# S5 mixer of a four-layer diffusion backbone: eight groups' block scans on GpSimd, a pair of modulation panels in the next feed-forward, another order at the entry and the first gate

## The chip, the cores and the metric

One core of a Trainium2 chip. The metric is the device time of one execution in microseconds, the median of several. Lower is better.

## What is computed

The reference takes 256 latent tokens and 256 context tokens of width 1024 through four layers. Layer i has a token mixer (0: latent attention, 1: Hyena, 2: S5, 3: FNet) and then a SwiGLU feed-forward. Each sub-layer is wrapped in RMS norms and in shifts, scales and gates from a conditioning vector ("modulation", `silu(c) @ mod_w[i] + mod_b[i]`). The part in question is layer 2:

```python
def s5_scan(u, lam_bar, b_bar, h0, reverse):
    bu = jnp.einsum('bngc,gsc->bngs', u.astype(jnp.complex64), b_bar)
    a = jnp.broadcast_to(lam_bar, bu.shape)
    a_cum, xs = lax.associative_scan(_lin_rec, (a, bu), axis=1, reverse=reverse)
    return xs if h0 is None else xs + a_cum * h0[:, None]
...
    def glu(y, dtype):
        g = jax.nn.gelu(y.astype(dtype), approximate=False)
        a, b = jnp.split(g @ w_glu + b_glu, 2, axis=-1)
        return a * jax.nn.sigmoid(b)
```

There are 64 groups of 16 channels, 64 complex states per group, two directions; the context is scanned first and its last state starts the latents' scan.

## The kernel before

Everything is fp32. A large product is made of three products of rounded parts: each weight panel of 1 MB (1024 x 256) is fetched by SyncE (SP) into a ring of two slots, ScalarE rounds it to `w_hi` in two halves (L889), VectorE makes the remainder `w_lo` in two halves (L896), and TensorE multiplies hi by hi, hi by lo and lo by hi (L935 to L937). A ring slot is refilled when its second remainder half is done. `p0` is the number of S5's first weight panel in the list of all; SP works through that list, and `mods.refill(sp, p)` issues the fetches of modulation panels whose place is at most p.

Modulation: 24 units (layer, which of six vectors) of four panels each, 1 MB a panel, in a ring of two. `mods.place(key, n, before)` gives the next n panels to a place in the program and says where in SP's order the later fetches go. A panel is 8 matmuls in the trace's 16 instructions (L402); a finished unit is moved by ScalarE (L413), turned by two transposes on TensorE (L377) and gets its bias on VectorE (L423).

The S5 mixer, in the order of its work. (1) Entry: tokens go from `h` to `u` by small DMAs, half from SP and half from GpSimd. TensorE, in `tensor`, injects four groups at a time into one of two banks (`inject`, L2708), the bank is moved to SBUF (`move_injected`, L2716: steps 0 to 3 on VectorE, the rest on ScalarE), TensorE turns it (`turn_states`, L2727), and ScalarE writes it into `e` (two copies of 64 partitions; the helper's line in the trace is L2776). There are 16 such steps. VectorE meanwhile copies the table of powers (`tab`, L2537) and from it the factors (`lab`, in a PSUM bank, L2540 to L2543; `signed`, in SBUF, L2546). The semaphore `placed` counts all of VectorE's and ScalarE's moves, `e_moved` the copies into `e`, and `moved(n)` says which count of `placed` stands for move n.

(2) Scans: a latent and context sequence is 8 blocks of 8 chunks. `inside` (L2557 to L2560) runs within the blocks, seven iterations of four dependent instructions, on groups 0 to 15, 16 to 31 and 32 to 63, all on VectorE. `across` (L2630 to L2633) joins the block ends and `carries` (L2638 to L2648) adds them; groups 0 to 31 do these on GpSimd, groups 32 to 63 on VectorE. GpSimd waits for VectorE's 56th step; VectorE's carries wait for GpSimd's, as they share scratch. That scratch lies in the weight ring, so the panels of `w_glu` are fetched after VectorE's last step.

(3) Output: TensorE adds Toeplitz products (L2746), modulation panels ("turned", "states", "late"), and the products of states with output weights for each half (L2760); the results are collected (ScalarE, L2776; VectorE, L2682), turned (L2770), get the skip term (L2585), GELU (L2818), and are rounded and split (L2613, L2621). (4) Gate: `Gated` multiplies by eight panels of `w_glu`; panels 2j and 2j+1 give chunks 2j and 2j+1 of the value and of the gate; ScalarE's sigmoid (L2835) and VectorE's product (L2601) free the banks for the panel after the next. The join (`Join`) then updates the residual and normalises.

## Time and profile before

| | us |
|---|---|
| median of 3 runs | 2127.68 (2125.67 to 2129.32) |
| the profiled execution | 2128.39 |
| its span, first to last instruction | 2126.6 |
| mean granted TensorE clock | 0.982 |
| busy: PE / DVE / ACT / POOL | 2023.1 / 1229.8 / 890.6 / 166.4 |

PE is TensorE, DVE VectorE, ACT ScalarE, POOL GpSimd. All times of rows are microseconds from the start of the span. Busy times of engines overlap; a stage is limited by the wait that ends last in it. The S5 mixer lies at about 1496 to 1637 us, its feed-forward follows.

### The profile page before, as it was taken

What the parts mean: (1) busy time and instruction counts of PE and PEld (TensorE: products, weight loads), DVE (VectorE), ACT (ScalarE), POOL (GpSimd) and SP (SyncE); (2) the same over time, 40 slices, a digit from 0 to 9 for tenths busy, and PEclk for the clock granted to TensorE, in tenths of its full rate; (3) what the DMA queues carried; (4) which work ended last, traced back from release to release, by engine and by line L of the source; (5) the groups of instructions that cost most, each with busy time, mean ns of one, the idle gap of its engine ahead of it and who ended that gap; (6) DMA issues with size and microseconds to landing.
All of it is one profiled execution on the core that took longest, in us unless ns stands there. A gap on an engine that the chain in (4) does not pass through costs nothing.

```text
span 2126.6 us, 32366 instructions
## 1 busy us (share of the span) xinstructions
PE 2023.1 (95%) x13489; PEld 1619.7 (76%) x13489; DVE 1229.8 (58%) x2055; ACT 890.6 (42%) x1469; POOL 166.4 (8%) x255
## 2 busy tenths in 40 slices
PE   6999999999999989999999999999668999999998
PEld 4775566777777767776768888887357999789997
DVE  5232553555656647667664665764986645656454
ACT  3432334433332354214454433334645544545444
POOL 0000100102101101001000210021230000000000
PEclk9999999999999999999999999999989999999999
DMA  8434441446444556443333443343984655434552
GB/s 309 161 115 161 143 149 48 157 158 193 165 173 170 188 163 213 159 158 129 100 104 115 122 146 102 124 134 98 338 320 164 213 183 185 160 109 142 184 181 100
DMA packets 227247, 342.18 MB, mean 161 GB/s; under 512 B 9591, under 2 KB 190626, under 8 KB 224861
## 3 DMA queue, kind: packets, MB, share of 16 engines
q1 hardware_dynamic: 216064, 310.27, 42.3%
q0 software_dynamic: 10320, 29.58, 4.8%
q8 instruction: 107, 1.75, 0.3%
q10 hardware_dynamic: 716, 0.26, 0.0%
q14 instruction: 40, 0.32, 0.0%
HBM read 317.66 MB, written 24.51 MB: 161 GB/s over the span
## 4 chain that ended last, share of the span: by engine, by line
PE 87%; DVE 6%; ACT 2%; DMA 2%; POOL 1%; issue 1%; SPq 1%; ACTq 0%; DVEq 0%; POOLq 0%
PE bank L935 25%; PE bank L936 23%; PE bank L937 23%; PE bank L402 3%; PE bank L1850 1%; PE bank L1419 1%; PE bank L2214 1%; PE bank L631 1%; DMA ring<-mla_w_in 1%; PE bank L621 1%; PE bank L2092 1%; DVE arena L701 1%; PE bank L1393 1%; PE bank L1809 1%; PE bank L2892 1%
## 5 line engine op out<-in xcount | busy, mean ns | idle before, releaser
L935 PE MATMUL bank<-h_hi,w_hi 128*128 128x512 f32 (+1 forms) x1480 | 510.8, 345 | 10.9 <-DVE h_lo L705 6.1
L937 PE MATMUL bank<-h_hi,w_lo 128*128 128x512 f32 (+1 forms) x1480 | 504.2, 341 | 0.0
L936 PE MATMUL bank<-h_lo,w_hi 128*128 128x512 f32 (+1 forms) x1480 | 504.1, 341 | 0.0
L896 DVE TENSOR_TENSOR w_lo<-ring,w_hi 128x1024 fp32r<-128x1024 f32 (+1 forms) x282 | 323.7, 1187 | 300.2 <-ACT w_hi L889 300.1
L889 ACT ACTIVATE w_hi<-ring 128x1024 fp32r<-128x1024 f32 (+1 forms) x282 | 274.4, 1019 | 115.1 <-PE bank L937 106.4
L935 PEld LDWEIGHTS bank<-h_hi,w_hi 128*128 128x128 f32 x1480 | 282.5, 191 | 48.1 <-DVE h_lo L705 8.4
L937 PEld LDWEIGHTS bank<-h_hi,w_lo 128*128 128x128 f32 x1480 | 282.3, 191 | 32.2 <-issue 0.2
L936 PEld LDWEIGHTS bank<-h_lo,w_hi 128*128 128x128 f32 x1480 | 282.6, 191 | 29.5 <-issue 0.2
L935 PE MATMUL bank<-g_hi,w_hi 128*128 128x512 f32 (+1 forms) x704 | 241.2, 343 | 0.0
L936 PE MATMUL bank<-g_lo,w_hi 128*128 128x512 f32 (+1 forms) x704 | 237.0, 337 | 0.0
L937 PE MATMUL bank<-g_hi,w_lo 128*128 128x512 f32 (+1 forms) x704 | 236.7, 336 | 0.0
L935 PEld LDWEIGHTS bank<-g_hi,w_hi 128*128 128x128 f32 x704 | 133.5, 190 | 23.5 <-issue 9.5
L1138 ACT ACTIVATE g_hi<-arena 128x512 fp32r<-128x512 f32 (+1 forms) x88 | 45.9, 525 | 239.5 <-DVE arena L1163 239.5
L937 PEld LDWEIGHTS bank<-g_hi,w_lo 128*128 128x128 f32 x704 | 133.5, 190 | 14.3
L936 PEld LDWEIGHTS bank<-g_lo,w_hi 128*128 128x128 f32 x704 | 133.6, 190 | 12.8
L1132 ACT ACTIVATE arena<-bank 128x512 f32<-128x512 f32 (+1 forms) x88 | 42.8, 491 | 187.8 <-PE bank L937 186.2
L1163 DVE TENSOR_TENSOR arena<-arena,bank 128x512 f32<-128x512 f32 (+1 forms) x88 | 48.2, 552 | 118.8 <-PE bank L937 116.9
L402 PE MATMUL bank<-mod_ring,silu_c 128*32 128x256 f32 x1408 | 97.0, 398 | 10.3 <-DMA mod_ring<-mod_w 10.3
L935 PE MATMUL bank<-h_hi,hy_w_hi 128*128 128x512 f32 x192 | 76.9, 400 | 2.6 <-DVE h_lo L705 2.6
L402 PEld LDWEIGHTS bank<-mod_ring,silu_c 128*32 128x32 f32 x1408 | 38.6, 112 | 50.5 <-issue 20.2
L937 PE MATMUL bank<-h_hi,hy_w_lo 128*128 128x512 f32 x192 | 75.5, 393 | 0.0
L936 PE MATMUL bank<-h_lo,hy_w_hi 128*128 128x512 f32 x192 | 75.4, 393 | 0.0
(390 smaller groups left out, 3178.3 us busy)
## 6 DMA issues: line engine op xcount, KB each, us to landing
ring<-ffn_w SPq DMA_DIRECT2D x120, 1024.0 KB, 5.1
mod_ring<-mod_w SPq DMA_DIRECT2D x88, 1024.0 KB, 7.0
ring<-ffn_w SPq DMA_DIRECT2D x16, 768.0 KB, 4.7
ring<-hy_w_in SPq DMA_DIRECT2D x12, 1024.0 KB, 5.2
arena<-mod_w SPq DMA_DIRECT2D x8, 1024.0 KB, 17.8
s_in_weights<-arena POOLq DMA_DIRECT2D x32, 256.0 KB, 3.1
s_out_weights<-arena POOLq DMA_DIRECT2D x16, 512.0 KB, 3.4
arena<-s_in_weights SPq DMA_DIRECT2D x8, 1024.0 KB, 7.5
```

The lines of the kernel that those rows point to most:

```text
L402: last = nc.tensor.matmul(MODB[32 * g:32 * g + 32, 0:256], silu_c[:, k, :], self.slot(m)[:, kk, 256 * g:256 * g + 256], start=(k == 0), st ...
L621: last = nc.tensor.matmul(bank[5][32 * g:32 * g + 32, 0:P], ones[:, :], SQ[:, c, g * P:(g + 1) * P], start=(c == 0), stop=(c == KD - 1))
L631: last = nc.tensor.matmul(bank[4][32 * g:32 * g + 32, 0:2 * P], ones[:, :], self.zx[:, c % 2, g, :, :].rearrange("p z t -> p (z t)"), star ...
L701: nc.vector.tensor_tensor(SQ[:, k, 0:n], x[:, k, 0:n], bank[4][:, 0:n], ALU.mult).then_inc(x_normed, 1)
L889: nc.scalar.activation(self.hi[:, i % SPLIT, a:b], self.w.slot(i)[:, a:b], ACT.Copy).then_inc(w_rounded, 1)
L896: last = unit.tensor_tensor(self.lo[:, i % SPLIT, c:c + w], self.w.slot(i)[:, c:c + w], self.hi[:, i % SPLIT, c:c + w].bitcast(F32), ALU.s ...
L935: nc.tensor.matmul(o, w[0], v[0], start=first, stop=False)
L936: nc.tensor.matmul(o, w[0], v[1], start=False, stop=False)
L937: return nc.tensor.matmul(o, w[1], v[0], start=False, stop=last)
L1132: nc.scalar.activation(self.silus[:, q, 0:n], self.out(i, q)[:, 0:n], ACT.Silu).then_inc(ffn_silu, 1)
L1138: nc.scalar.activation(g_hi[:, c + q, 0:n], self.silus[:, q, 0:n], ACT.Copy).then_inc(ffn_g_rounded, 1)
L1163: nc.vector.tensor_tensor(self.silus[:, q, 0:n], self.silus[:, q, 0:n], self.out(i, q)[:, 0:n], ALU.mult).then_inc(ffn_product, 1)
```

## The change

Four things, all around S5. `keep_busy` issues 64 transposes ahead of the first injection. At the entry, moves 2 and 3 stand among the table copies, move 4 goes to VectorE. GpSimd does `inside` for groups 0 to 7 with a copy of the factors in SBUF (`early`), and VectorE's first slice is groups 8 to 15. In the gate, VectorE does the second half of panel 0's remainder ahead of the second skip product; ScalarE loads the sigmoid's table ahead of panel 2's rounding, and chunk 0's sigmoid and product stand between the two halves of panel 2. The place "turns" is gone; its two panels are done after products 6 and 12 of layer 2's feed-forward (through the numbering, each later place takes panels two lower), and the pair of fetches that stood ahead of VectorE's last step stands ahead of w_glu's panel 7.

```diff
+        def keep_busy(pe, dst, n):
+            for _ in range(n):
+                nc.tensor.transpose(dst[:, 0:P], ident[:, :], ident[:, :])
...
-            PARTS = ((slice(0, 16), slice(16, 32)), (slice(32, 64),))
+            EARLY = slice(0, 8)
+            PARTS = ((slice(8, 16), slice(16, 32)), (slice(32, 64),))
+            INSIDE = 4 * (BLK - 1)
...
+                pool.wait_ge(self.placed, 2 + 8 + 1 + 8 + 1 + 4)
+                pool.wait_ge(self.e_moved, 2 * self.EARLY.stop // 4)
+                scratch = self.raw.rearrange("p i s g -> p (i s g)")
+                self.inside(nc.gpsimd, self.EARLY, [self.early[:, a] for a in range(2)], scratch[:, 0:P], scratch[:, P:2 * P], then)
+                pool.wait_ge(self.e_moved, 2 * self.NB)
+                pool.wait_ge(self.step, self.SCAN[0])
...
-                mods.place((self, "late"), 2, p0 + 0.4)
-                mods.place((self, "turns"), 2, p0 + 7)
+                mods.place((self, "late"), 2, p0 + 7)
...
-                mods.refill(sp, p0 + 0.4)
                 sp.wait_ge(self.step, sum(self.SCAN))
...
+                self.move_injected(dve, V.tensor_copy, 2)
+                dve.wait_ge(self.placed, 3 + 8)
                 for a, slot in ((0, 0), (2, BLK - 1)):
...
+                self.move_injected(dve, V.tensor_copy, 3)
+                dve.wait_ge(self.placed, 4 + 16)
                 for a in range(2):
+                    V.tensor_copy(self.early[:, a], self.lab[:, a, self.EARLY]).then_inc(self.placed, 1)
                     V.tensor_copy(self.signed[:, a], self.lab[:, 2 + a, 0:32]).then_inc(self.placed, 1)
-                for n in range(2, 4):
-                    self.move_injected(dve, V.tensor_copy, n)
+                self.move_injected(dve, V.tensor_copy, 4)
...
-                dve.wait_ge(self.carried, self.ACROSS + self.CARRIES)
+                dve.wait_ge(self.carried, self.INSIDE + self.ACROSS + self.CARRIES)
...
-                        self.up.split.remain(dve, 0, 0)
+                        for half in range(2):
+                            self.up.split.remain(dve, 0, half)
...
-                mods.vector(dve, (self, "turns"))
-                self.up.split.remain(dve, 0, 1)
                 self.split_values(dve, 1)
...
                 for c in range(KD):
-                    if c % 2 == 0:
+                    if c == 0:
+                        self.up.split.remain(dve, SPLIT, 0)
+                    elif c % 2 == 0:
                         self.up.split.ahead(self.up.split.remain, dve, c)
                     dve.wait_ge(self.gate, c + 1)
...
-                    if c % 2:
+                    if c == 0:
+                        self.up.split.remain(dve, SPLIT, 1)
+                    elif c % 2:
...
-                return n + 1 + (18 if n >= 2 else 0)
+                return n + 1 + (0, 0, 8, 16)[n] if n < 4 else n + 1 + 20
...
             def tensor(self, pe):
+                keep_busy(pe, bank[self.INJECT[1]], 64)
...
-                    if hf:
-                        mods.tensor(pe, (self, "turns"))
...
-                    if n == 3:
-                        act.wait_ge(self.placed, self.moved(3))
-                    if 3 <= n < self.NB - 1:
+                    if n == 4:
+                        act.wait_ge(self.placed, self.moved(4))
+                    if 4 <= n < self.NB - 1:
                         self.move_injected(act, copy, n + 1)
...
-                mods.scalar(act, (self, "turns"))
+                preload(ACT.Sigmoid)
...
-        TICKS = {0: lambda i: int(i % 3 > 0 and i < 33), 1: lambda i: 0, 2: lambda i: 0, 3: lambda i: 0}
+        TICKS = {0: lambda i: int(i % 3 > 0 and i < 33), 1: lambda i: 0, 2: lambda i: int(i in (6, 12)), 3: lambda i: 0}
```

ScalarE's half of the gate is changed in the same way as VectorE's (`round` for `remain`), and its waits on `carried` are raised by `INSIDE`. The body of `inside` is the old one with the engine, the factors and the scratch as arguments.

## Rows read from the trace of the kernel before

**Rows 1.** The page: shares of the chain that ended last, by engine.
```profile
PE 87%; DVE 6%; ACT 2%; DMA 2%; POOL 1%; issue 1%; SPq 1%; ACTq 0%; DVEq 0%; POOLq 0%
```

**Rows 2.** Windows: stretch, its length, busy PE, PEld, DVE, ACT, POOL, clock, DMA share, GB/s.
```profile
1493.00:1501.60 8.60, 0.02 (x5) 0.00 (x1) 8.60 (x15) 7.01 (x10) 3.81 (x8) 0.76 0.80 253
1501.60:1504.00 2.40, 2.40 (x12) 1.45 (x14) 2.40 (x5) 1.89 (x3) 0.59 (x2) 0.50 0.74 170
...
1650.00:1800.00 150.00, 149.96 (x1245) 149.75 (x1245) 82.00 (x114) 72.54 (x107) 0.00 (x0) 1.00 0.58 191
```

**Rows 3.** Timeline of DVE, entry: start, busy, instruction, count, idle before and its releaser.
```profile
1504.77 1.28 DVE L2716 COPY ring<-bank 128x512 f32<-128x512 f32 x2
1505.97 1.18 DVE L2537 COPY ring<-ring 128x128 f32<-128x128 f32 x8
...
1508.34 0.36 DVE L2546 COPY ring<-bank 128x64 f32<-128x64 f32 x2
...
1512.99 0.43 DVE L2557 TENSOR_TENSOR bank<-bank,arena 128x256 f32<-128x256 f32 x1 [3.11 <-ACT arena L2776]
```

**Rows 4.** Timeline of PE, entry.
```profile
1501.60 3.29 PE L2708 MATMUL bank<-arena 128*64 128x256 f32 x16 [8.58 <-DMA arena<-h_sb]
...
1507.70 1.08 PE L2708 MATMUL bank<-arena 128*64 128x256 f32 x8
```

**Rows 5.** Timeline of ACT, its last two pairs of copies into `e`.
```profile
1530.62 2.43 ACT L2776 ACTIVATE arena<-bank 64x512 f32<-64x512 f32 x4
```

**Rows 6.** Timeline of DVE, first steps of groups 32 to 63, of across, of carries.
```profile
1536.97 0.70 DVE L2557 TENSOR_TENSOR bank<-bank,arena 128x512 f32<-128x512 f32 x1
...
1556.42 0.27 DVE L2630 TENSOR_TENSOR bank<-bank,arena 128x64 f32<-128x64 f32 x1
...
1564.51 0.23 DVE L2638 COPY arena<-arena 128x64 f32<-128x64 f32 x1 [0.79 <-POOL arena L2648]
```

**Rows 7.** Timeline of POOL, first step of across, first of carries, last of carries.
```profile
1537.08 0.35 POOL L2630 TENSOR_TENSOR ring<-ring,arena 128x64 f32<-128x64 f32 x1 [28.09 <-DVE arena L2560]
...
1548.13 0.31 POOL L2638 COPY arena<-arena 128x64 f32<-128x64 f32 x1
...
1562.31 2.10 POOL L2648 TENSOR_TENSOR arena<-arena,ring 128x896 f32<-128x896 f32 x1
```

**Rows 8.** Timelines of ACT, DVE and PE, from the collected output to panel 2.
```profile
1579.12 2.00 ACT L889 ACTIVATE s_w<-ring 128x1024 fp32r<-128x1024 f32 x2 [0.80 <-DMA ring<-s_w_glu]
...
1592.39 2.01 ACT L889 ACTIVATE s_w<-ring 128x1024 fp32r<-128x1024 f32 x2 [4.93 <-DMA ring<-s_w_glu]
1594.42 1.28 ACT L2835 ACT_TABLE_LOAD   x1
...
1582.15 2.16 DVE L2585 SCALAR_TENSOR_TENSOR arena<-h_sb,vec,bank 128x128 f32<-128x128 f32 x8 [0.72 <-PE bank L2770]
...
1584.31 1.22 DVE L896 TENSOR_TENSOR s_w<-ring,s_w 128x1024 fp32r<-128x1024 f32 x1
...
1585.91 0.39 PE L935 MATMUL bank<-s_y_hi,s_w 128*128 128x256 f32 x1 [0.94 <-DVE s_y_lo L2621]
...
1597.31 0.39 PE L935 MATMUL bank<-s_y_hi,s_w 128*128 128x256 f32 x1 [2.51 <-DVE arena L2601]
```

**Rows 9.** Timeline of PE: eight transposes, the place "turns", a panel in the mid join.
```profile
1573.29 1.09 PE L2770 MATMUL bank<-ident,arena 128*128 128x128 f32 x8 [1.80 <-ACT arena L2776]
...
1578.75 1.93 PE L402 MATMUL bank<-mod_ring,silu_c 128*32 128x256 f32 x32
...
1643.67 1.93 PE L402 MATMUL bank<-mod_ring,silu_c 128*32 128x256 f32 x16
```

**Rows 10.** The page's groups: the 88 modulation panels from the ring, 16 instructions each.
```profile
L402 PE MATMUL bank<-mod_ring,silu_c 128*32 128x256 f32 x1408 | 97.0, 398 | 10.3 <-DMA mod_ring<-mod_w 10.3
```

**Rows 11.** Line L2514 from 1545 to 1555: issues of the last output weights, time to landing.
```profile
L2514 SPq DMA_DIRECT2D arena<-s_out_weights x4: 432/432/468, 1549.9 to 1551.3; - x4
...
DMA to landing us min/median/max: 11.5/14.5/18.3
```

More of the change, by code:

```diff
@@ L2421, in gpsimd @@
                     self.tokens(pool, 1, qt)
-                pool.wait_ge(self.e_moved, 2 * self.NB)
-                pool.wait_ge(self.step, self.SCAN[0])
                 steps = [0]
@@ L2453, in __init__ @@
                 self.signed = spare[:, 2048 + 896:2048 + 1024].rearrange("p (a g r) -> p a g r", a=2, r=2)
+                self.early = spare[:, 2048 + 864:2048 + 896].rearrange("p (a g r) -> p a g r", a=2, r=2)
                 self.rows = self.t0.rearrange("p (a n) -> p a n", a=2)
@@ L2537, in vector @@
                         V.tensor_copy(dst, src).then_inc(self.placed, 1)
-                dve.wait_ge(self.placed, 2 + 8)
+                self.move_injected(dve, V.tensor_copy, 2)
+                dve.wait_ge(self.placed, 3 + 8)
                 for a, slot in ((0, 0), (2, BLK - 1)):
@@ L2564, in vector @@
                         dve.wait_ge(self.e_moved, 2 * gs.stop // 4)
-                        inside(gs)
+                        self.inside(V, gs, [self.lab[:, a, gs] for a in range(2)], self.scaled, self.t1, scan)
                 gs = slice(32, 64)
                 self.across(V, gs, self.scaled[:, 0:64], self.t1[:, 0:64], (self.lab[:, 2, gs], self.lab[:, 3, gs]), scan)
-                dve.wait_ge(self.carried, self.ACROSS + self.CARRIES)
+                dve.wait_ge(self.carried, self.INSIDE + self.ACROSS + self.CARRIES)
                 self.carries(V, slice(32, 64), self.t0, self.t1, scan)
@@ L2622, in split_value, with inside @@
                                         ALU.subtract).then_inc(mix_split, 1)
+            def inside(self, unit, gs, factors, ta, tb, scan):
+                n, blocks = gs.stop - gs.start, 2 * CH // BLK
+                wide = [f.unsqueeze(3).unsqueeze(4).to_broadcast([P, n, 2, 2, blocks // 2]) for f in factors]
+                ta, tb = (v[:, 0:n * 2 * blocks].rearrange("p (g r a b) -> p g r a b", r=2, a=2, b=blocks // 2) for v in (ta, tb))
+                for i in range(1, BLK):
+                    prev, cur = self.e[:, gs, :, :, i - 1, :], self.e[:, gs, :, :, i, :]
+                    scan(unit.tensor_tensor(ta, wide[0], prev, ALU.mult), False)
+                    scan(unit.tensor_tensor(tb[:, :, ::-1], wide[1], prev, ALU.mult))
+                    scan(unit.tensor_tensor(ta, ta, tb, ALU.add))
+                    scan(unit.tensor_tensor(cur, cur, ta, ALU.add))
             def across(self, unit, gs, ta, tb, factors, scan):
@@ L2789, in scalar @@
                     mods.scalar(act, (self, key))
-                act.wait_ge(self.carried, self.ACROSS + self.CARRIES - 4)
+                act.wait_ge(self.carried, self.INSIDE + self.ACROSS + self.CARRIES - 4)
                 self.block_ends(copy, 0, self.s_moved)
@@ L2794, in scalar @@
                 self.backward(copy, 0, self.s_moved, (0,))
-                act.wait_ge(self.carried, self.ACROSS + self.CARRIES)
+                act.wait_ge(self.carried, self.INSIDE + self.ACROSS + self.CARRIES)
                 self.forward(copy, 0, self.s_moved, (1,))
@@ L2829, in scalar @@
                 for c in range(KD):
-                    if c % 2 == 0:
+                    if c == 0:
+                        self.up.split.round(act, SPLIT, 0)
+                    elif c % 2 == 0:
                         self.up.split.ahead(self.up.split.round, act, c)
@@ L2836, in scalar @@
                                          bias=vcol("s5_b_glu", KD + c)).then_inc(self.gate, 1)
-                    if c % 2:
+                    if c == 0:
+                        self.up.split.round(act, SPLIT, 1)
+                    elif c % 2:
                         self.up.split.ahead(self.up.split.round, act, c)
```

12 lines of the change are left out of this document (removed).

## The prediction

> **What bounds the kernel now.** I read the shares of the chain first. They say that TensorE sets the end nearly everywhere: 87% of the span is PE, 6% DVE, 1% POOL [rows 1]. From 1650 to 1800 us, in the feed-forward of layer 2, PE is busy 149.96 of 150 us at a granted clock of 1.00 [rows 2]. So work put there costs its full length. The S5 mixer is the exception: from 1504.8 to 1597.3 us the timelines show a relay of other engines. I read them in the order of the relay.
>
> First, entry. DVE leaves the join at 1504.77, moves two injected banks, copies the tables and labels, and then idles 3.11 us until ScalarE has delivered the first 16 groups at 1512.99 [rows 3]. Second, scans. DVE never stops from 1512.99 to the end of its scan across blocks. GpSimd starts at 1537.08, once DVE has done groups 0 to 31, and finishes 27.3 us later. DVE then has waited 0.79 us for it and starts its own carries at 1564.51 [rows 6, 7]. DVE and GpSimd are thus within 0.8 us of each other, and both hang on DVE's first 56 steps. Third, gate. Call T the end of DVE's carries, 1573.70 (the release of the weight ring; 9.19 us after 1564.51). Panel 0 of w_glu lands at T+5.42; panel 2 can be fetched only after the second half of panel 0 has been split, at T+11.83 (1584.31 plus 1.22), and is rounded from T+18.69; then come a table load, the sigmoid and the gate product, and PE, idle for 2.51 us, goes on at T+23.61 [rows 8]. From there it is paced by itself.
>
> **Part 1, entry.** Move 2 is put ahead of the labels, move 3 ahead of the early and signed copies, and move 4 goes from ScalarE to DVE. With a move at 0.64, a table block at 1.18 (until 1507.15), eight labels 1.15 and a pair of copies 0.27 [rows 3], DVE now runs: move 2 at 1507.25 (its injection has just ended), labels to 1509.1, move 3 to 1509.75, four copies to 1510.35, move 4 at 1510.45 to 1511.1. PE's injection 3 ends at 1508.7 [rows 4], so it turns bank 2 then, where it had to wait for a move that DVE began only at 1508.61, injects 4, and turns bank 3 at 1510.3 to 1510.9 (eight transposes take 1.09 [rows 9], four about 0.6; eight injections 1.0). ScalarE, rid of one move, then writes groups 12 to 15 in 1.2 us: 1512.2. DVE starts at 1512.25 instead of 1512.99: **0.75 us gained**, 0.3 to 0.9. ScalarE's last group, done at 1533.05 before [rows 5], comes at about 1532.3.
>
> **Part 2, fewer groups on DVE.** Its first slice shrinks from 16 groups to 8. Fourteen iterations at 16 groups took 1536.97 less 1512.99 = 23.98, so 1.71 each; seven at 32 groups took 19.45, so 2.78 each [rows 3, 6]. The slope (1.07 per 256 columns) gives 1.18 for 128 columns; a line from the 64-column iteration of the scan across (7.3 us for seven, 1.05 each) gives 1.27. I take 1.23, so 8.6 us instead of 12.0: **3.4 gained**, 3.0 to 3.7. DVE's 56 steps end at 1512.25+8.6+12.0 = 1532.85, and ScalarE's last group is there in time by half a microsecond.
>
> GpSimd has to do the eight groups in the meantime. Its 28 steps of 64 columns took 11.05, 0.395 each, and a step of 896 columns 2.10 [rows 7]; on the line, 128 columns cost 0.53 at most, 0.51 on the mean, so 28 take 14.4 us. It starts when the early labels are there, 1510.4, and ends near 1525, with 8 us to spare: cost nothing. The point from which it counts is 22.4 us (0.80 a step). Everything behind moves with the 56 steps: GpSimd starts at 1532.95, ends 27.33 later at 1560.3, DVE's carries follow. **Parts 1 and 2: 4.15.** T becomes 1569.55. What is late next: the last output panel (issued at 1551.3, landing 18.3 us later, at 1569.6 [rows 11]) is needed at T+1.05 = 1570.6, so a margin of 1 us and no more. The two modulation panels that leave this place were behind it in the same queue, and their going does not bring it earlier.
>
> **Part 3, the filler.** 64 transposes go ahead of the first injection, into an idle time of 8.58 us that begins at 1493.0 [rows 4]. A block of eight took 1.09, of which the steady pitch is about 0.11 to 0.13 [rows 9]; 64 take 7.0 to 8.3, and end by 1501.3. The idle stretch has a clock of 0.76, the first injections 0.50: 16 instructions in 3.29 us where 8 take 1.08 at full clock [rows 2, 4]. Held at 1.00 they would end 1.1 us sooner, at 1503.8. That is worth nothing, since DVE comes for the first bank at 1504.77 [rows 3]. Upper end of the cost: in the next join one modulation panel of 16 instructions takes 1.93 where at full clock two of them do [rows 9]; at that ratio of 2 the 64 would take 14 to 16 us. The stretch begins at full clock with PE just out of work, so I take the low end. The Trainium skill, "TensorE: Matmul & The Clock Gate", Part 1, says that the throttled clock is the default and that work releases it; by that the filler keeps 1.00, and the trace agrees in that the clock is 0.50 after the idle time.
>
> **Part 4, the gate.** PE loses two modulation panels (1.93 us [rows 9]) ahead of the last transposes, which end at T+6.6, and ScalarE has rounded both halves of panel 0 by T+7.42. DVE does both halves of the remainder (T+6.5 to T+8.87) ahead of the skip product, which so starts at T+8.9 instead of T+8.45 and ends at T+11.05. The first new y_lo follows 0.4 later: PE resumes at T+11.5 (before, T+12.21). Panel 0's rest is 24 products, 2.87 us; panel 1's first remainder is ready at T+14.5, and PE does panel 1 in 5.85 us, to **T+20.4**. Meanwhile panel 2 is asked for at T+8.87 and rounded from T+15.7 (the same 6.86 us of transit [rows 8]). The table load of 1.28 goes under that transit. First half rounded T+16.7, its remainder T+18.05; sigmoid of chunk 0 at T+17.55, since PE ends that chunk at T+17.45; gate product to T+19.15; second remainder T+20.35. All before PE wants it. PE starts panel 2 at T+20.4 instead of T+23.61: **3.2 gained**. What is late next: panel 3's first remainder, about T+25.9 against PE's T+26.25; 0.35 us of margin. Bounds: 1.5 (a landing 1.7 late) to 3.6.
>
> **Part 5, what is given back.** The pair of panels is now done at products 6 and 12 of layer 2's feed-forward. 88 panels took 97.0 us [rows 10], 1.10 each, and PE is full there: **2.2 lost**, 1.9 (twice 0.97) to 2.5. Nothing covers it. Their fetches stand in SP's queue ahead of weight panels 11 and 17 of that feed-forward; each is 1 MB where the DMA is busy 0.58, and the wait for it is over by then. The pair left at 0.4 goes ahead of w_glu panel 7, where a pair was before. Third, the turn of unit 21 moves with the numbering into the mid join, in front of a panel (1643.67, 1.93 us) that ends just as DVE's reciprocal does: two transposes at half clock, **0.5 lost**, 0 to 0.6. The move of unit 22 on ScalarE and a 0.17 us bias on DVE hide beside PE's products.
>
> **Sum.** 2128.39 (the profiled execution: span 2126.6 and 1.8 around it) − 4.15 − 3.2 + 2.2 + 0.5 = 2123.7. That execution is 0.7 above the median of 2127.68, so 2123.0. The bounds of the parts, combined so that not all fall on one side, give 2121.5 to 2124.8.
>
> **Rivals.** (a) *The gate gains only part.* If panel 2 or 3 comes late, or DVE's cross product, which stands ahead of panel 3's remainder, waits for ScalarE, PE stalls again. For it: margins of 0.35 us. Against it: the landings seen are steady. With none of the 3.2 the time is 2126.2; with half, 2124.6. (b) *The scan does not shorten.* GpSimd over 0.80 a step, or DVE slowed beside it, or the output panel later than T+1. Against: DVE's 512-column step costs only what its slope from 256 columns says while GpSimd runs beside it [rows 6, 7]. With only 1 of the 4.15 left the time is 2126.2. The Trainium skill, "SBUF — State Buffer", Who interferes with whom, says that a DVE instruction with two SBUF inputs and a GpSimd instruction that reads SBUF block each other; here each DVE step takes one operand from a PSUM bank, so by that rule too nothing blocks. (c) *The moved work is hidden*, or costs less than the average panel, and the turn is free: 2.7 less, 2120.3. Against: PE is full. (d) *The filler becomes the wait, and the kernel is slower.* PE's first injection must begin by about 1503.6 to serve DVE at 1504.77. Each 1 us beyond it costs 1 us; the gain is gone when 64 transposes last 15.3 us (0.24 each), and at 18 us (0.28, a cold transpose with its weight load) the time is 2130.5. For it: the clock is down at 0.76 on the mean of that stretch. Against: it fell while PE was idle. (e) *No effect*: the parts cancel more fully than I have them, 2126 to 2128.
>
> **Chances.** Forecast 0.57; (a) 0.15; (b) and (e) 0.10; (c) 0.12; (d) 0.06. The predicted time is 2123.0. The range that leaves out (d) and the ends of (b), (c) and (e) is 2120.5 to 2126.8. A measurement of this kernel tells a change from none from about 0.2%, 4.3 us, so from 2123.4 down. Over half of the forecast's own spread and all of (c) lie below it: faster 0.49. The rest of the forecast, (a), (b), (e): same 0.43. Slower 0.08, (d) and a little for what I don't see.
>
> **What would show it.** In the changed profile: DVE's scans begin 0.7 us earlier against the join, and their first slice takes 8.6 us; GpSimd's inside pass ends before the 56th step; DVE's carries begin 8.1 us after the end of the last slice, as now; PE idles under 0.3 us between panels 1 and 2 of the gate; the table load lies under the transit; the modulation panels add 1.1 us each in the feed-forward; the filler ends before the tokens land. It is wrong if PE's first injection starts after 1503.6, if the gap ahead of panel 2 stays, or if a new wait for the output weights follows T.

## The result, and the profile after

The changed kernel takes 2118.71 us (median of 5, 2116.40 to 2120.69) against 2128.06 for the kernel before (5 executions, 2125.67 to 2129.32). The ratio is 0.9954, interval [0.9941, 0.9967]: faster. The forecast was 2123.0 with a range from 2120.5 to 2126.8, so the time lies below the range. Both kernels were timed again later. Over 15 executions the changed kernel's mean is 2120.0 (2116.4 to 2123.3), over 107 later ones the kernel before has 2127.9 (2122.8 to 2132.6): the difference of the means is 7.8 us, give or take 1.0. So the first five executions flattered the change by about 1.5 us, and some 3 us more than the forecast remain. The mean of 15, 2120.0, lies below the range too, by 0.5.

The chain of the profiled execution (2118.71; span 2116.9; clock 0.987) has the same shares as [rows 1]:

```profile
PE 87%; DVE 6%; DMA 2%; ACT 2%; POOL 1%; issue 1%; SPq 1%; ACTq 0%; DVEq 0%; POOLq 0%
```

**Entry.** Windows of after, as [rows 2], over the same stretch (length; busy PE, PEld, DVE, ACT, POOL; clock; DMA share; GB/s), then its timeline of PE:

```profile
1493.00:1501.60 8.60, 7.53 (x72) 6.97 (x64) 8.60 (x16) 7.08 (x10) 3.42 (x7) 1.00 0.81 265
1501.60:1504.00 2.40, 1.88 (x16) 1.06 (x16) 2.40 (x5) 1.70 (x4) 0.77 (x2) 1.00 0.78 181
```

```profile
1493.32 7.21 PE L533 MATMUL bank<-ident 128*128 128x128 f32 x64
1502.12 1.95 PE L2724 MATMUL bank<-arena 128*64 128x256 f32 x16 [1.59 <-DMA arena<-h_sb]
```

The 64 transposes take 7.21 us and end at 1500.5, before the tokens land. The granted clock, 0.76 and 0.50 there before, is 1.00, and the first 16 injections take 1.95 instead of 3.29 [rows 4]. DVE comes for the first bank at 1505.14, long after them, so nothing is won by it, as forecast.

Timeline of DVE in after, as [rows 3] and [rows 6]:

```profile
1505.14 1.28 DVE L2732 COPY ring<-bank 128x512 f32<-128x512 f32 x2
...
1510.80 0.69 DVE L2732 COPY ring<-bank 128x512 f32<-128x512 f32 x1 [0.23 <-PE bank L2724]
1512.61 0.30 DVE L2635 TENSOR_TENSOR bank<-bank,arena 128x128 f32<-128x128 f32 x1 [1.13 <-ACT arena L2792]
...
1520.85 0.43 DVE L2635 TENSOR_TENSOR bank<-bank,arena 128x256 f32<-128x256 f32 x1
...
1532.81 0.70 DVE L2635 TENSOR_TENSOR bank<-bank,arena 128x512 f32<-128x512 f32 x1
...
1560.35 0.23 DVE L2654 COPY arena<-arena 128x64 f32<-128x64 f32 x1 [0.83 <-POOL arena L2664]
```

From DVE's first move to its first scan it is 7.47 us, where it was 8.22: the forecast 0.75. The first slice takes 1520.85 less 1512.61, 8.24 us, 1.18 an iteration (8.6 forecast, 12.0 before). Carries begin 0.83 us after they could, as before. Timeline of POOL in after, first and last inside step, first step of across, last of carries:

```profile
1510.66 0.40 POOL L2635 TENSOR_TENSOR ring<-ring,arena 128x128 f32<-128x128 f32 x1 [1.30 <-DVE ring L2561]
...
1523.57 0.46 POOL L2638 TENSOR_TENSOR arena<-arena,ring 128x128 f32<-128x128 f32 x1
1532.95 0.35 POOL L2646 TENSOR_TENSOR ring<-ring,arena 128x64 f32<-128x64 f32 x1 [8.92 <-DVE arena L2638]
...
1558.15 2.10 POOL L2664 TENSOR_TENSOR arena<-arena,ring 128x896 f32<-128x896 f32 x1
```

GpSimd's 28 steps take 13.4 us, 0.48 each (14.4 forecast), and then it waits 8.92 us for DVE: hidden. The cost beside it is nil: DVE's 256-column step that starts at 1520.85 with GpSimd at work takes 0.43, and the same step took 0.43 before with GpSimd idle [rows 3]. The Trainium skill, "SBUF — State Buffer", Who interferes with whom, makes the shared port pair the only place where the two can block each other; that the times are equal agrees.

**Gate.** T, the end of DVE's carries, is 1569.51. Timelines of ACT and of PE in after, as [rows 8]:

```profile
1574.99 2.00 ACT L894 ACTIVATE s_w<-ring 128x1024 fp32r<-128x1024 f32 x2 [0.83 <-DMA ring<-s_w_glu]
...
1583.68 1.28 ACT L475 ACT_TABLE_LOAD   x1
```

```profile
1577.45 0.35 PE L940 MATMUL bank<-s_y_hi,s_w 128*128 128x256 f32 x1 [1.20 <-DVE s_w L901]
...
1580.89 0.39 PE L940 MATMUL bank<-s_y_hi,s_w 128*128 128x256 f32 x1 [0.34 <-DVE s_y_lo L2625]
...
1589.88 0.28 PE L940 MATMUL bank<-s_y_hi,s_w 128*128 128x256 f32 x1
```

Panel 0 lands at T+5.48, PE resumes at T+11.38 (forecast T+11.5), the table load lies under the transit of panel 2, and PE begins that panel without a gap at 1589.88, T+20.37 (forecast T+20.4).

So the S5 steps came out as worked. The surplus is behind them. Here is the kernel cut at seven instructions of PE and DVE, each length the difference of two starts of the timelines. "Join" is from the gate's end to the first product of the feed-forward, "layer 3" from FNet's first channel product to the first output transpose; its code isn't touched.

| us | start | start to T | T to panel 2 | gate | join | feed-forward | post join | layer 3 |
|---|---|---|---|---|---|---|---|---|
| before | 1504.8 | 68.90 | 23.64 | 37.89 | 13.72 | 200.41 | 5.89 | 262.71 |
| after | 1505.1 | 64.37 | 20.37 | 37.78 | 13.13 | 202.03 | 5.62 | 259.82 |
| forecast of the difference | 0 | −4.15 | −3.2 | 0 | +0.5 | +2.2 | 0 | 0 |

Of the 9.7 us between the spans, 4.53 and 3.27 are the scans and the gate. The feed-forward gives back 1.62, not 2.2; the join is 0.59 shorter where I had it 0.5 longer; layer 3 is 2.89 shorter for no reason that the diff holds. That is what the experiments are for.

### The profile page after: what moved, and what is told of

Same layout as the page of the kernel before. It is cut to its first block, busy times and chain, and to the rows that moved or that the text cites. A ratio compares the mean times of both kernels' runs of the same rounds, so it can differ in the third digit from the quotient of the medians.

```text
span 2116.9 us, 32526 instructions
## 1 busy us (share of the span) xinstructions
PE 2023.9 (96%) x13553; PEld 1621.6 (77%) x13553; DVE 1226.7 (58%) x2058; ACT 889.9 (42%) x1469; POOL 178.2 (8%) x283
## 4 chain that ended last, share of the span: by engine, by line
PE 87%; DVE 6%; DMA 2%; ACT 2%; POOL 1%; issue 1%; SPq 1%; ACTq 0%; DVEq 0%; POOLq 0%
PE bank L940 25%; PE bank L941 23%; PE bank L942 23%; PE bank L402 3%; PE bank L1855 1%; PE bank L1424 1%; PE bank L2219 1%; DMA ring<-mla_w_in 1%; PE bank L636 1%; PE bank L626 1%; DMA ring<-ffn_w 1%; PE bank L2097 1%; PE bank L1398 1%; DVE arena L706 1%; PE bank L1814 1%
## 5 line engine op out<-in xcount | busy, mean ns | idle before, releaser
L940 PE MATMUL bank<-h_hi,w_hi 128*128 128x512 f32 (+1 forms) x1480 | 510.1, 345 | 11.8 <-DVE h_lo L710 6.9
L402 PE MATMUL bank<-mod_ring,silu_c 128*32 128x256 f32 x1408 | 96.4, 396 | 11.5 <-DMA mod_ring<-mod_w 11.5
```

The costliest lines, as they stand in the source:

```text
L402: last = nc.tensor.matmul(MODB[32 * g:32 * g + 32, 0:256], silu_c[:, k, :], self.slot(m)[:, kk, 256 * g:256 * g + 256], start=(k == 0), st ...
L940: nc.tensor.matmul(o, w[0], v[0], start=first, stop=False)
```

## The experiments

There are sixteen runs. Each time below is a median, its ratio to the kernel before on the same chip beside it. In all, theory A is that the surplus is stretches at the half clock that come and go with the execution or with the point in time at which idle times lie; theory B is that the changed work makes it.

**Parts undone, one at a time, in the changed kernel.** No filler:

```diff
-                keep_busy(pe, bank[self.INJECT[1]], 64)
```

> The changed kernel without the 64 transposes. Theory A (the filler is worth nothing at its place, since VectorE comes for the first bank later; the surplus of the result over the forecast, about 5 us, is half-clock stretches that fall away later, in the mid join and in layer 3, by where the work comes to lie in time): the first injections run at a granted clock of 0.5 again and take 3.3 us for 16 instructions, VectorE's first move and the end of the S5 carries don't move by more than 0.3 us, and the median is that of the changed kernel within 1.5 us, the later half-clock stretches staying as they are. Theory B (the filler itself keeps the clock up later): the mid join and layer 3 show their old half-clock stretches again, and the median rises by 3 to 5 us.

Measured 2120.94, 0.9965 [0.9953, 0.9977]. Timeline of PE, then of DVE:

```profile
1499.67 3.27 PE L2724 MATMUL bank<-arena 128*64 128x256 f32 x16 [8.79 <-DMA arena<-h_sb]
```

```profile
1510.11 0.30 DVE L2635 TENSOR_TENSOR bank<-bank,arena 128x128 f32<-128x128 f32 x1 [1.12 <-ACT arena L2791]
```

The injections are at half clock again, and DVE's first scan comes 7.48 us after its first move (1502.63), against 7.47 with the filler. The filler is worth nothing there. The total agrees within the scatter with the changed kernel's mean of 2120.0.

The pair of panels back in S5:

```diff
-                mods.place((self, "late"), 2, p0 + 7)
+                mods.place((self, "late"), 2, p0 + 0.4)
+                mods.place((self, "turns"), 2, p0 + 7)
...
-        TICKS = {0: lambda i: int(i % 3 > 0 and i < 33), 1: lambda i: 0, 2: lambda i: int(i in (6, 12)), 3: lambda i: 0}
+        TICKS = {0: lambda i: int(i % 3 > 0 and i < 33), 1: lambda i: 0, 2: lambda i: 0, 3: lambda i: 0}
```

The early fetch and the calls for "turns" on PE, ScalarE and DVE, not shown, are back too.

> The changed kernel with the two modulation panels (and their fetches) back at their old places in the S5 output and none in the feed-forward of layer 2. Theory A (what is moved costs its full length in the feed-forward, 1.1 us a panel, and was hidden in S5, where VectorE now reaches the skip product at T+8.9 anyhow): PE starts panel 2 of the gate no later than 0.3 us after the changed kernel, the feed-forward is 2.2 us shorter, the turn leaves the mid join (0 to 0.6), so the median is 2 to 3 us below the changed kernel, give or take 1.7 us for each half-clock stretch that comes or goes. Theory B (moving them is what brought the surplus): the median is 2 to 5 us above the changed kernel.

Measured 2121.34, 0.9961 [0.9948, 0.9974]: no difference from the changed kernel that could be told. Timeline of ACT:

```profile
1573.86 2.01 ACT L894 ACTIVATE s_w<-ring 128x1024 fp32r<-128x1024 f32 x2 [2.41 <-DMA ring<-s_w_glu]
```

T is 1566.79 here, so panel 0 lands at T+7.07 instead of T+5.48, and panel 2 begins at T+21.97: 1.60 later, where I expected 0.3 at most. The feed-forward is 2.58 shorter in the pair of profiles. Windows over the whole of it, in after and then here, show a granted clock of 1.00 in both, so this is the price of the pair without any share of the clock, 1.29 a panel:

```profile
1640.79:1842.82 202.03, 200.80 (x1683) 194.55 (x1683) 108.73 (x160) 99.57 (x158) 0.00 (x0) 1.00 0.55 184
```

```profile
1640.15:1839.60 199.45, 198.40 (x1651) 193.59 (x1652) 108.50 (x160) 99.66 (x158) 0.00 (x0) 1.00 0.53 172
```

The feed-forward also takes 202.0 with the pair in the profiles with the scan undone and with the gate's order undone and in both of the second form of fillers (all below), and 199.45 without it in that of the kernel before with fillers. I had expected a median 2 to 3 us lower, and that missed: the mean is 2120.0, as in the changed kernel. The move of the panels is thus nearly a null sum: 1.6 won at the gate, 2.6 given back in the feed-forward, and nothing to be told in the executions.

All 16 first groups on DVE again, nothing of `inside` on GpSimd:

```diff
-            PARTS = ((slice(8, 16), slice(16, 32)), (slice(32, 64),))
+            PARTS = ((slice(0, 16), slice(16, 32)), (slice(32, 64),))
...
-                self.inside(nc.gpsimd, self.EARLY, [self.early[:, a] for a in range(2)], scratch[:, 0:P], scratch[:, P:2 * P], then)
```

> The changed kernel with all 16 first groups' block scans on VectorE and none on GpSimd; the rest as changed. Both theories: VectorE's 56 steps and everything to the end of the carries come 3.4 us later (3.3 to 3.5), the gate keeps its 3.2 to 3.4. Theory A: the total rises by 3.4 plus or minus 1.7 for each half-clock stretch that comes or goes in layer 3, so a single number between 1.7 and 6.8, with the mean granted clock telling which. Theory B (layer 3 depends on something other than where the work lies in time): exactly 3.4 within 0.7.

Measured 2124.60, 0.9982 [0.9974, 0.9991]. Timeline of DVE, its first scan:

```profile
1512.37 0.43 DVE L2634 TENSOR_TENSOR bank<-bank,arena 128x256 f32<-128x256 f32 x1 [1.13 <-ACT arena L2791]
```

That is 7.49 after its first move (1504.88): the entry order keeps its gain. Start to T is 68.23, 3.86 more than in the changed kernel, so the scan is worth 3.9 (3.4 forecast) and the entry order 0.7. The executions say 4.4 more on the mean.

The gate's order back:

```diff
-                        for half in range(2):
-                            self.up.split.remain(dve, 0, half)
+                        self.up.split.remain(dve, 0, 0)
...
-                preload(ACT.Sigmoid)
```

Panel 2 is again rounded and split whole ahead of chunk 0's sigmoid and product; those lines are not shown.

> The changed kernel with the old order in the gate (second remainder half of panel 0 behind the skip product, no early table load, panel 2 rounded in one go). Both theories: the gate loses its 3.4 us: PE idles over 2 us ahead of panel 2 again. Since the place 'turns' stays gone, the skip product could start 0.5 us earlier than before, so the loss may be 2.9 to 3.4. Theory A: total up by that plus or minus 1.7 for each half-clock stretch that comes or goes; theory B: exactly that within 0.7.

Measured 2121.76, 0.9971 [0.9959, 0.9983]; T to panel 2 is 21.19, only 0.82 more. A miss: I had expected most of the 3.2 to go. Timeline of ACT:

```profile
1586.03 2.01 ACT L894 ACTIVATE s_w<-ring 128x1024 fp32r<-128x1024 f32 x2 [3.32 <-DMA ring<-s_w_glu]
1588.06 1.28 ACT L2846 ACT_TABLE_LOAD   x1
```

The table load is again behind the rounding, but panel 2 is rounded from T+16.3 and not from T+18.7 [rows 8], as without "turns" everything ahead of it is earlier. So two single undoings cost 1.6 and 0.8, and both together had won 3.3. The next kernel undoes both (the two diffs above):

> The kernel before with the entry order, the filler and GpSimd's inside pass, and neither the moved panels nor the new gate order: the two of them that were undone singly cost 1.6 and 0.8 us between T (end of DVE's carries) and panel 2 of the gate, where both together had won 3.27. If they overlap (each hides part of what the other removes), T to panel 2 is back at 23.6 here, 3.2 more than in the changed kernel. If they add up, it is 20.4 + 1.6 + 0.8 = 22.8. The feed-forward is shorter by 2.2 to 2.6, as with the panels back alone. The whole: 2118.7 + 3.2 - 2.4 = 2119.5 if nothing else moves; by theory A up to 4 more where layer 3's first products fall to half clock.

Measured 2121.18, 0.9971 [0.9959, 0.9982]. Timeline of PE:

```profile
1571.70 1.93 PE L402 MATMUL bank<-mod_ring,silu_c 128*32 128x256 f32 x32
...
1577.25 0.55 PE L940 MATMUL bank<-s_y_hi,s_w 128*128 128x256 f32 x1 [2.59 <-DVE s_w L901]
...
1590.89 0.38 PE L940 MATMUL bank<-s_y_hi,s_w 128*128 128x256 f32 x1 [0.40 <-DVE arena L2604]
```

T to panel 2 is 24.27, 3.9 more. That is also more than the 23.5 to 23.9 of the kernel before: here the first 15 products of the gate come at a pitch of 0.21 us, where they come at 0.12 before, so some of the 3.9 may be the clock's. The two effects overlap even with 3.3 for both: either one alone hides most of the stall, and the effect of one depends on whether the other is there. For the whole that matters little, since this kernel is spared the panels' 2.6 us in the feed-forward; its mean is 2121.3.

**Delays.** If the point in time decides (theory A), a delay with nothing in it must move layer 3. Behind product 20 of layer 2's feed-forward, where PE is full, 16 transposes were put into the kernel before and into the changed one, and 31 into the kernel before in a further run:

```diff
+                    if self.nth == 2 and i == 20:
+                        pe.wait_ge(mod_moved, 23)
+                        keep_busy(pe, MODB, 16)
```

> The kernel before, with 16 transposes (0.11 us each by the profile of after, 64 in 7.2) after product 20 of layer 2's feed-forward, where TensorE is full: a delay of 1.8 us and nothing else. Theory A (the surplus of some 5 us is half-clock stretches that come and go with the point in time at which the short idle times of the joins and of layer 3 lie, whatever work was changed): layer 3, from FNet's first channel product to its first output transpose, may change its length without being touched; it was 262.7 before and 259.8 after, and any length between them is possible here; the whole moves by anything from -2 to +3 us. Theory B (the surplus is made by the changed work itself): layer 3 stays within 0.4 of 262.7 and the whole is 1.8 us longer, 2129.9 against 2128.1.

> The same with 31 transposes, 3.4 us. Theory A: layer 3 again anywhere between 259.8 and 262.7, not the same as with 16; the whole -1 to +5 us. Theory B: layer 3 at 262.7, the whole 3.4 longer, 2131.5.

> The changed kernel with the same 16 transposes at the same place. Theory A: layer 3, 259.8 in the changed kernel, may lose what it had won, up to 262.7: the whole 1.8 to 4.7 longer than the changed kernel. Theory B: layer 3 at 259.8, the whole 1.8 longer, 2120.5.

Measured, as p1, p2 and p3: 2129.45 (1.0013 [1.0004, 1.0022]), 2132.36 (1.0022 [1.0012, 1.0032]) and 2121.79 (0.9976 [0.9966, 0.9985]). On the means that is 1.9, 4.4 and 2.4 longer than the same kernel without, for 1.8, 3.4 and 1.8 us of transposes. Layer 3 was 262.9, 263.0 and 263.7 in the three profiles. A delay costs its length and at most 1 us more, so the place in time by itself isn't what the change gained by; that half of theory A falls. But 263.7 in a changed kernel that had 259.8 left the other half: a draw of each execution.

**The same programs again.**

> The changed kernel unaltered, beside the others of this call, since its 2118.71 rests on 5 executions and a mere delay of 1.8 us gave 2121.8. If that place in time is what it owes its surplus to (theory A), its layer 3 is short again, near 259.8, and the median within 1.5 us of 2118.7. If the five executions were only lucky draws of a scatter that every version shares, the median is 2120 to 2122 and the profile shows layer 3 anywhere from 259.8 to 263.7.

> The changed kernel a third time. Draw: layer 3 at 259.8 to 263.7, median 2119 to 2121. Property: layer 3 below 262.0 and median 2118.5 to 2120.5.

> The kernel before, unaltered, profiled again. Its single profile has joins, feed-forward and layer 3 of 13.7, 200.4 and 262.7 us; the same program may draw others. If the surplus is a draw (the half-clock stretches of a single execution): a profile whose layer 3 is 260 to 262 comes up in one of two. If it is a property of the changed kernel: layer 3 at 262.7 or above in both.

> As the run before it: a further draw of the same program, layer 3 at 260 to 262 if draws decide, at 262.7 or above if not.

Measured: after again, r1 and r2, 2120.00 and 2120.55 (0.9968 [0.9956, 0.9981] and 0.9966 [0.9953, 0.9978]), before again, q1 and q2, 2128.17 and 2128.44 (1.0000 and 1.0002). The profiles differ from one execution of a program to the next:

| us | start | start to T | T to panel 2 | gate | join | feed-forward | post join | layer 3 |
|---|---|---|---|---|---|---|---|---|
| before | 1504.8 | 68.90 | 23.64 | 37.89 | 13.72 | 200.41 | 5.89 | 262.71 |
| q1 | 1504.2 | 68.89 | 23.94 | 37.89 | 14.15 | 201.29 | 5.01 | 262.94 |
| q2 | 1502.8 | 68.89 | 23.51 | 37.88 | 13.25 | 200.69 | 5.01 | 260.79 |
| after | 1505.1 | 64.37 | 20.37 | 37.78 | 13.13 | 202.03 | 5.62 | 259.82 |
| r1 | 1505.1 | 64.48 | 20.25 | 37.78 | 13.36 | 203.72 | 5.01 | 261.73 |
| r2 | 1504.0 | 64.41 | 20.31 | 37.79 | 14.10 | 202.28 | 5.01 | 261.90 |
| mean after less mean before | +0.8 | −4.47 | −3.39 | −0.10 | −0.18 | +1.88 | −0.09 | −1.00 |

The S5 cuts are steady within about 0.4 us. Layer 3 isn't, and its 260.8 comes up in the kernel before too. Where it comes from is seen in the granted clock. Windows of ten microseconds at the start of layer 3's feed-forward, for before, q1, q2, after, r1 and r2 in this order (the second number in brackets counts PE's instructions):

```profile
1918.00:1928.00 10.00, 10.00 (x74) 10.00 (x75) 8.74 (x25) 7.59 (x15) 0.00 (x0) 0.86 0.01 2
```

```profile
1917.00:1927.00 10.00, 10.00 (x62) 10.00 (x63) 8.41 (x25) 7.73 (x15) 0.00 (x0) 0.70 0.00 0
```

```profile
1914.00:1924.00 10.00, 10.00 (x86) 10.00 (x85) 8.74 (x24) 7.34 (x14) 0.00 (x0) 1.00 0.01 2
```

```profile
1910.00:1920.00 10.00, 10.00 (x86) 10.00 (x85) 8.74 (x24) 7.34 (x14) 0.00 (x0) 1.00 0.01 2
```

```profile
1911.00:1921.00 10.00, 9.78 (x69) 9.78 (x70) 8.74 (x26) 7.99 (x16) 0.00 (x0) 0.83 0.01 2
```

```profile
1911.00:1921.00 10.00, 10.00 (x83) 10.00 (x84) 8.74 (x25) 7.76 (x15) 0.00 (x0) 1.00 0.01 2
```

PE is full or nearly so in all of them; at clock 1.00 it gets 83 to 86 instructions done, at 0.70 it gets 62. That feed-forward lasts 193.8 us in q2, after and r2, 195.1 in before, 195.3 in r1 and 196.5 in q1: 1.3 us a step, with the clock. FNet's first 32 products and what hangs on them vary likewise, between 9.7 (after) and 11.8 us (r2). So the 2.89 us of layer 3 between the first two profiles are a draw in which before had three such stretches and after one: the granted clock fell at 1852.5, 1862.8 and 1917.4 in before, and at 1846.3 in after. The expectation "one in two" for q1 and q2 came out so: one of each.

The same is seen in the mid join, in one program. Timeline of PE in after:

```profile
1634.44 1.07 PE L481 MATMUL bank<-r_post,sel 64*128 64x128 f32 x4
1635.44 0.69 PE L377 MATMUL bank<-ident,mod_rows 128*128 128x128 f32 x2
1636.05 1.94 PE L402 MATMUL bank<-mod_ring,silu_c 128*32 128x256 f32 x16
...
1640.79 0.39 PE L940 MATMUL bank<-h_hi,w_hi 128*128 128x256 f32 x1 [1.11 <-DVE h_lo L710]
1641.01 0.28 PE L941 MATMUL bank<-h_lo,w_hi 128*128 128x256 f32 x1
```

and in r1:

```profile
1640.99 0.58 PE L940 MATMUL bank<-h_hi,w_hi 128*128 128x256 f32 x1 [0.26 <-DVE h_lo L710]
1641.37 0.41 PE L941 MATMUL bank<-h_lo,w_hi 128*128 128x256 f32 x1
```

In r1 the first 17 products come at a pitch of 0.21 instead of 0.12 us, and its feed-forward is 203.7 instead of 202.0.

One part of the join is no draw. From the gate's end to the spread at L481 it is 7.32, 7.81 and 7.42 us in the three profiles of before, 6.78, 6.66 and 7.13 in those of after: 0.66 less on the mean. From the spread to the first product it is 6.40, 6.34, 5.83 and 6.35, 6.70, 6.97: 0.48 more, in which the turn lies (forecast 0.5). It costs that only at half clock: where the whole stretch runs at full clock it takes 5.83 both without the turn (the panels back) and with it (the first form of fillers, below). The first number has its reason on ScalarE. Timeline of PE in before, of ACT in before, and of ACT in after:

```profile
1636.04 0.41 PE L621 MATMUL bank<-arena,ones 128*32 128x128 f32 x4 [0.34 <-ACT arena L579]
```

```profile
1633.31 2.01 ACT L889 ACTIVATE w_hi<-ring 128x1024 fp32r<-128x1024 f32 x2 [5.57 <-DMA ring<-ffn_w]
```

```profile
1625.56 2.01 ACT L894 ACTIVATE w_hi<-ring 128x1024 fp32r<-128x1024 f32 x2 [5.29 <-DMA ring<-ffn_w]
```

ScalarE rounds the feed-forward's second panel as it lands, and its squares of the gate's last chunks stand behind. The panel lands 1.89, 1.07 and 1.47 us ahead of the gate's end in before, and 2.10, 2.23 and 2.08 in after, r1 and r2. PE waits for the squares 0.34 to 1.15 us in before, and not at all in after. With the filler or the panels' move undone the lead was 1.11 and 1.44 and the wait was back. But with the panels' move and the gate's order both undone it was 2.18 without a wait, so no single piece is shown to bring the earlier landing. The lead is 1.9 at most in the three profiles of before, p1 and p2, and 2.1 or more in the three of after and p3; why, I can't say.

**Can the draw be forced?** Transposes in the joins' idle times should hold the clock. First form, in the changed kernel, 12 and 5 ahead of the last two cross sums:

```diff
                     c = self.zx_at
+                    if self.n == LAT and self.pre and c >= KD - 2:
+                        mods.wait_read(pe)
+                        keep_busy(pe, SUMS, (12, 5)[c - KD + 2])
```

> The changed kernel with 12 and 5 transposes ahead of TensorE's last two waits for the cross sums in the joins behind layers 2 and 3's mixers and feed-forward, where it idles 1.56 and 0.77 us. Theory A: if half-clock stretches follow from those idle times, the joins' products and the first ones behind them run at full clock, the granted clock rises from 0.987, and 1 to 3 us fall away: 2116 to 2118. Theory B: the joins stay as they are, as DVE sets their end, and the time is 2118.7, or up to 1 us more where a filler runs past its wait.

Measured 2123.30, 0.9979 [0.9970, 0.9988], 3.1 slower than the changed kernel on the means, though the mean clock rose to 0.9865. In FNet's own join there was no idle time at that place, and from the first channel product to the second spread it took 61.9 us, against 60.3 in p3, the changed kernel with the delay, whose first 32 products of FNet take the same 11.8. A filler ahead of a wait that is over is plain work. Second form, by the idle times of the profile of after, in the unused half of a bank:

```diff
+                    if self.n == LAT and self.pre and c == KD - 1:
+                        keep_busy(pe, SUMS[:, 2 * P:], 5)
...
+                    if self.n == LAT:
+                        keep_busy(pe, SUMS[:, 2 * P:], 9)
                     pe.wait_ge(*self.small.after(7))
...
                     mods.tensor(pe, (self, 1))
+                if self.n == LAT and self.parts:
+                    keep_busy(pe, SUMS[:, 2 * P:], 8)
```

> The changed kernel with transposes in three idle times of TensorE in the joins behind the latents' sub-layers (5 ahead of the last cross sum, 9 ahead of the second spread, 8 ahead of the first product of a feed-forward; idle times of 0.8, 1.3 and 1.1 us in the profile of after), in a part of a bank that nothing else uses. Theory A: first products of FNet and of both feed-forwards run at full clock; FNet's entry stays at 9.8 us and layer 3 at or below 259.8 in every profile, the clock is 0.988 or more, and the median is 2115.5 to 2118.5. Theory B: nothing or up to 1 us of loss in the joins, 2118.7 to 2121.

> The fillers in the joins' waits a second time, beside the changed kernel: if they hold the clock, it is 0.988 again in nearly every execution and the median is 2 to 3 us under the changed kernel's; if the first result was a draw, both medians agree within 1 us.

Measured 2116.76 (0.9952 [0.9938, 0.9965]) and 2117.20 (0.9950 [0.9938, 0.9963]). Over both, ten executions have a mean of 2117.6, against 2120.0 for the changed kernel's fifteen: 2.4 us less, give or take 1.3, and a mean clock of 0.988 or 0.989 in every one of the ten. It beats both kernels, and by its own interval of the difference that isn't a draw, though small. Timeline of PE, second profile:

```profile
1632.38 1.07 PE L402 MATMUL bank<-mod_ring,silu_c 128*32 128x256 f32 x16
1633.38 1.20 PE L533 MATMUL bank<-ident 128*128 128x128 f32 x9
1634.51 0.71 PE L481 MATMUL bank<-r_pre,sel 64*128 64x128 f32 x4
1635.15 1.07 PE L402 MATMUL bank<-mod_ring,silu_c 128*32 128x256 f32 x16
1636.15 1.09 PE L533 MATMUL bank<-ident 128*128 128x128 f32 x8
1637.34 0.38 PE L946 MATMUL bank<-h_hi,w_hi 128*128 128x256 f32 x1
```

Both panels take 1.07, where after had 1.94 for one, and the join is 12.7 us. The granted clock is 1.00 from the gate's end at 1624.60 to the first product at 1637.34. The Trainium skill, "TensorE: Matmul & The Clock Gate", Part 1, has it that throttling is the default and activity releases it; this profile agrees in that the clock did not fall where PE had work in its waits. The same in the kernel before:

> The same transposes in the kernel before. Theory A: the half-clock stretches behind its mid join (10.2 us in the records), in FNet's entry and at the start of layer 3's feed-forward go; feed-forward of layer 2 from 200.4 to about 199, layer 3 from 262.7 to about 260, mean clock from 0.982 to 0.985 or more, the whole 2122.5 to 2125. Theory B (the surplus came from the changed work): as before, 2128, or up to 1 us more.

Measured 2128.31, 1.0000 [0.9991, 1.0010]: my expectation (2122.5 to 2125) missed. Its eleven executions fall in two: four at a mean clock of 0.986 or 0.987 take 2123.6 to 2125.4, the other seven, at 0.981 to 0.985, 2126.8 to 2132.0. The profiled one (2129.85) is of the second kind: its gate took 39.3 and its mid join 15.8 us instead of 37.9 and 13.7. Timeline of PE, then a window of its mid join (clock 0.50) and one of the first products behind it (clock 1.00):

```profile
1647.82 2.18 PE L533 MATMUL bank<-ident 128*128 128x128 f32 x9
```

```profile
1643.60:1650.40 6.80, 6.72 (x37) 3.96 (x36) 4.04 (x10) 0.56 (x2) 0.00 (x0) 0.50 0.19 47
1653.12:1658.12 5.00, 5.00 (x42) 5.00 (x43) 5.00 (x16) 3.53 (x8) 0.00 (x0) 1.00 0.92 309
```

The clock fell at 1643.6, although the first five transposes had begun at 1642.96, and then they themselves cost double: nine took 2.18 us, against 1.20 in the changed kernel. But it was back ahead of the first product, and the feed-forward took 199.45, against 200.4 to 201.3 in the three profiles of before. So in this execution the feed-forward lost nothing to the clock, and the gate and the join lost more than that. Whether the transposes brought the clock back no run shows, and why it falls earlier in the kernel before is open.

## Why the prediction was wrong

The mechanisms inside S5 were right, place by place. The sum was too small: some of its terms were mis-sized, one gain was missing from it, and it took the clock of the untouched rest as fixed. And the yardstick was a single profile.

*Part 1, entry*: 0.75 forecast, 0.75 in the profile, 0.7 with the scan undone. *Part 2, scan*: 3.4 forecast, 3.8 in the first pair of profiles, 3.9 by the kernel that undoes it. The step that was mis-sized is the 128-column iteration, 1.18 and not 1.23. I had the 1.18 from the slope of two rows of DVE and moved away from it towards a row of another stage. GpSimd hid as said. *Part 3, filler*: 0 forecast, 0 measured. *Part 4, gate*: 3.2 forecast, 3.3 to 3.4 measured, PE's resumption at T+11.38 and panel 2 at T+20.37 within 0.15 us of their forecasts. But I had shared it out wrongly when I made the experiments: it isn't the order's gain. The panels' leaving gives 3.1 of it with the old order still there (24.27 less 21.19), the order 2.3 with the panels there (24.27 less 21.97), both 3.9; each of the three may hold some 0.6 of the clock, by the profile with both undone. *Part 5, given back*: 2.2 forecast, and this price was too low. At full clock the pair costs 2.58, 1.29 a panel where I had taken the average of 88, 1.10. That the three profiles on each side differ by only 1.9 goes with the clock of the first five microseconds: 0.78, 0.58 and 0.71 in those of before, 1.00, 0.61 and 1.00 in those of after. *The turn*: 0.5 forecast and 0.48 measured, but I made it the whole of the mid join, and the join has also lost PE's wait for ScalarE's squares, 0.66, for which the prediction had no term.

The forecast of the difference was 4.65. By three profiles each it is 6.5, by all executions 7.8 with 1.0 either way, by the first pair of profiles 9.7. From 4.65 to 6.5: scan 0.3, gate with its products 0.3, join 0.7, less 0.4 for the dearer pair, which makes 5.6; then the clock, 0.7 in the feed-forward and 1.0 in layer 3, less a start that is 0.8 later in the changed kernel (the code ahead of it is the same). The first four are errors of mine. The step that failed is the sum, "2128.39 (the profiled execution: span 2126.6 and 1.8 around it) − 4.15 − 3.2 + 2.2 + 0.5 = 2123.7": it has no term for the join's wait, its scan and its pair are mis-sized, and it takes the rest of the kernel for fixed. The same program's layer 3 lies anywhere from 259.8 to 261.9, and one from 260.8 to 262.9. The range had room for the bounds of the parts and for the rivals, and none for that.

What lies between 5.6 and the 7.8 of the executions stays open. Draws of single executions explain why the first pair of profiles said 9.7, but in a mean over 15 and 107 executions they should cancel, unless one program draws them more often than the other. This isn't excluded: the mean clock is 0.9838 in the changed kernel without its filler (five executions), against 0.9817 in the kernel before. By 0.9 us per 0.001 that would be worth 1.9 us, an estimate and an upper one, as part of it lies in S5's idle times. No run separates this, so theory B is refuted only for its strong form, a layer 3 that is short in every execution of the changed kernel.

Of the rivals, (a), (b), (d) and (e) didn't come. (c), moved work hidden, gives about the mean that was measured (2120.3), but by luck and not by its mechanism: the panels cost more than was said.

## What to carry to other kernels

Before a change of a few microseconds is judged, cut the kernel at fixed instructions and profile the same program three times: the cuts that don't repeat are no place to look for a cause, and what the untouched code does belongs in the range. When two edits aim at one stall, undo them singly and together, as each may hide the other's effect. A filler is worth its place only where PE waits anyway and where full-rate work follows; placed so, it gave 2.4 us on top in the changed kernel and nothing in the kernel before; placed also where PE had no wait it cost 3.1. And the price of moved work is best read from two profiles at the same clock: here the average over the whole kernel, 1.10 a panel, stood for 1.29.

## What the runs showed of the hardware

Within one program the time goes with the mean granted clock: by a line through the executions, 0.9 us per 0.001 for the kernel before and 1.2 for the changed one. That isn't so between programs: the filler at the entry raises the mean clock by 0.002 (0.9838 without it, 0.9857 with it, on the means) and gains nothing that could be told, as the stretch that it lifts lies in an idle time. GpSimd did 128-column tensor operations in 0.40 to 0.46 us, 0.48 from one to the next, where DVE beside it took 0.30. And 64 transposes of an fp32 block of 128 by 128 take 7.21 us, 0.11 each, at full clock.
